# Split instead of whole weights in a gated layer, with Silu, deeper weight buffers and another order of convolution taps

## The edit

- The six whole blocks of forget gate and queries are split; whole stay the first two and the four of the output gate.
- Seven raw places for four, five split places for four, with the order of the loads at the start kept; the scratch for dynamic DMAs is set to 1,024 bytes.
- ScalarE's Silu takes the place of a Sigmoid and a multiplication on VectorE: in the four SwiGLU layers, on the output gate, and after the convolution's layer norm.
- The taps go round-robin over the channel groups, by two tables (`ahead`, `behind_lo`), and eight of them come after `ho_sum`.
- On TensorE the memory key block 4 comes ahead of the convolution's transposes, not behind them. On VectorE one more split stands behind the gating product of the heads. Three memsets go from VectorE to GpSimd.

```diff
-RAW = 4
-RING = 4
+RAW = 7
+RING = 5
-WHOLE = [FIRST["ab_in"] + n for n in (0, 1, *range(10, 16), *range(20, 24))]
+WHOLE = [FIRST["ab_in"] + n for n in (0, 1, *range(20, 24))]
...
-                        nc.scalar.activation(sg[:, t, 0:w], PB[t][:, 0:w], ACT.Sigmoid, scale=scale).then_inc(f_sg, 1)
+                        nc.scalar.activation(sg[:, t, 0:w], PB[t][:, 0:w], ACT.Silu, scale=scale).then_inc(f_sg, 1)
...
-                def gated(n):
-                    for t in range(2):
-                        dve.wait_ge(f_sg, 12 * f + 2 * n + t + 1)
-                        times(sg[:, t, :], PB[t][:, :], t, sg[:, t, :]).then_inc(f_z, 1)
...
-            taps, made, comes = [0] * CC, [0] * CC, (0, 9, 17, 27)
+            taps, made, comes = [0] * CC, [0] * CC, (0, 7, 15, 23)
-                    c = c[1] if len(c) > 1 and c[0] == last[0] else c[0]
+                    c = min(c, key=lambda i: (i == last[0], taps[i]))
...
-            beside = (0, 6, 0, 7, 4, 4, 6, 5, 6, 6, 7, 6, 6, 1, 6, 6, 3, 10, 5, 0)
+            ahead = (0, 0, 0, 2, 3, 2, 3, 2, 3, 0, 0, 0, 3, 0, 0, 0, 0, 0, 6, 5)
+            behind_lo = (0, 5, 2, 0, 3, 0, 3, 0, 0, 6, 4, 5, 0, 4, 4, 0, 0, 7, 0, 0)
...
             masked_scores()
-            conv_taps(4)
+            conv_taps(9)
...
-                silu(h)
                 if h >= 2:
                     blk()
-                conv_taps(7 if h < 2 else 6)
-            conv_taps(CC * CV_K)
-            blk()
-            blk()
-
+                conv_taps((8, 8, 5, 14)[h])
             dve.wait_ge(ho_sum, 1)
             nc.vector.tensor_scalar(rv[:, 0:2 * HG_HEADS], PB[0][:, 0:2 * HG_HEADS], 1.0 / P, RMS_EPS, ALU.mult, ALU.add
                                     ).then_inc(var_ready, 1)
+            conv_taps(CC * CV_K)
+            blk()
             dve.wait_ge(conv_ps, 1)
...
                 mark(nc.vector.tensor_tensor(ho[:, h, :], ho[:, h, :], hg[:, h, :], ALU.mult))
+            blk()
             mem_blocks(2, 3)
...
             ins.then_inc(ho_sum, 1)
+            mem_blocks(1, 4, 5)
             for c in range(CC):
                 pe.wait_ge(conv_done, c + 1)
                 for t in range(2):
                     ins = nc.tensor.transpose(PB[2 + t][:, c * P:(c + 1) * P], conv[:, c, t * P:(t + 1) * P], ident)
             ins.then_inc(conv_ps, 1)
-            mem_blocks(1, 4, 5)
             pe.wait_ge(ho_da, HG_HEADS)
```

More of the change, by code:

```diff
@@ L44 @@
 BLK = TILES * P
-RAW = 4
-RING = 4
+RAW = 7
+RING = 5
 FFN_BLOCKS = 3 * FJ
 AHEAD = 2
+LATER = RAW - 4
 WARM = 10
@@ L344, in build @@
         kend_t, _ = region(s3, 2, 512)
-        sig_g = kv_mem[:, 3, 4 * S:8 * S].rearrange("p (a b) -> p a b", b=S)
         hg, at = region(at, HG_HEADS, S)
@@ L348, in build @@
         ho = ag
-        conv_sig_buf = hq
         state = [xs[:, 4 * k:4 * k + 4, 1, :].rearrange("p c (n v) -> p c n v", v=P) for k in range(2)]
@@ L373, in build @@
         mem_in, p_in, prm_in, cst_in, out_done, ones_set = sems("mem_in p_in prm_in cst_in out_done ones_set")
-        f_sg, f_z, f_h, f_t, f_hh, f_hl = sems("f_sg f_z f_h f_t f_hh f_hl")
+        f_sg, f_h, f_t, f_hh, f_hl = sems("f_sg f_h f_t f_hh f_hl")
         xt_ready, xt_ps, ss_ready, rs_ready, dg_ready, rb_ps, rb_ready = sems(
@@ L397, in build @@
             "sc_ps sc_ready kend_ps kend_tr ds_ps st_ready ho_ps ho_sq ho_sum rooted ho_da ho_dd ho_bc")
-        g_sig, g_silu, hy_f, hy_hi, hy_lo = sems("g_sig g_silu hy_f hy_hi hy_lo")
-        conv_done, conv_ps, conv_stat, conv_na, conv_nd, conv_t, conv_ln, cy_f, cy_hi, cy_lo = sems(
-            "conv_done conv_ps conv_stat conv_na conv_nd conv_t conv_ln cy_f cy_hi cy_lo")
+        g_silu, hy_f, hy_hi, hy_lo = sems("g_silu hy_f hy_hi hy_lo")
+        conv_done, conv_ps, conv_stat, conv_na, conv_nd, conv_t, conv_ln, cy_hi, cy_lo = sems(
+            "conv_done conv_ps conv_stat conv_na conv_nd conv_t conv_ln cy_hi cy_lo")
         xq_evac, xo_hi, xo_lo, late_in, pool_w, pool_ps, pool_hi, pool_lo, zt_ps = sems(
@@ L528, in _ @@
                     sp.dma_start(w_raw[:, k, :], w_d[k]).then_inc(raw_in[k], 16)
-            for b in range(RAW, NB):
-                if b in (RAW + 1, RAW + 2):
-                    h = b - RAW - 1
+            for b in range(4, NB):
+                if b in (5, 6):
+                    h = b - 5
                     sp.dma_start(xs[:, 4 * h:4 * h + 4, 0, :], x_d[:, 4 * h:4 * h + 4, :]).then_inc(x_in[h], 16)
-                if b == RAW + 3:
+                if b == 7:
                     sp.dma_start(ident, id_d).then_inc(prm_in, 16)
                     sp.dma_start(prm[:], prm_d).then_inc(prm_in, 16)
-                if b == 2 * RAW:
+                if b == 8:
                     sp.dma_start(mem_tok, mem_d).then_inc(mem_in, 16)
-                if b == 3 * RAW:
+                if b == 12:
                     sp.dma_start(cst[:], cst_d).then_inc(cst_in, 16)
-                if b in AHEAD_AT:
-                    l, free = AHEAD_AT[b]
+                if b - LATER in AHEAD_AT:
+                    l, free = AHEAD_AT[b - LATER]
                     sp.wait_ge(block_done, free)
@@ L544, in _ @@
                         sp.dma_start(ahead_raw[:, k, :], w_d[NB + AHEAD * l + k]).then_inc(ahead_in, 16)
-                if b in (FIRST["ffn3"] + 6, FIRST["ffn4"] + 6):
+                if b - LATER in (FIRST["ffn3"] + 6, FIRST["ffn4"] + 6):
                     l = 0 if b < FIRST["ffn4"] else 1
@@ L548, in _ @@
                     sp.dma_start(ln_rows, row_d[l]).then_inc(row_in, 16)
-                if b == FIRST["ffn3"] + 8:
+                if b - LATER == FIRST["ffn3"] + 8:
                     sp.wait_ge(block_done, FIRST["xa_q0"])
@@ L599, in _ @@
             root(("rms", 3), rs_tok[3], rs_var)
+            nc.gpsimd.memset(ub[:, :, 0:CV_K - 1], 0.0).then_inc(ones_set, 1)
+            nc.gpsimd.memset(go_on[:, :, :], 1.0).then_inc(ones_set, 1)
+            pool.wait_ge(ones_set, 4)
+            nc.gpsimd.memset(flat(go_on).rearrange("p (g s) -> p g s", s=HG_CHUNK)[:, :, 0:1], 0.0).then_inc(ones_set, 1)
             pool.wait_ge(hk_ready, 2)
@@ L908, in _ @@
                 part_hi(k)
+            for b in range(4, RING):
+                part_hi(b)
             token_ffn(0, FIRST["ffn1"])
@@ L1028, in _ @@
                 b = FIRST["ab_in"] + n
-                if not 12 <= n < 16:
-                    blk()
                 if n < 8 and n % 2:
@@ L1033, in _ @@
                     nc.scalar.activation(ag[:, n // 2, :], half(4 + n % 4, 0), ACT.Sigmoid).then_inc(ag_sig, 1)
+                if n == 12:
+                    act.wait_ge(f_ready, HG_HEADS)
+                    nc.scalar.activation(logf[:, :, :], logf[:, :, :], ACT.Ln).then_inc(logf_ready, 1)
+                blk()
                 if 8 <= n < 12:
@@ L1047, in _ @@
                     nc.scalar.activation(hq[:, n - 12, :], half(4 + n % 4, 0), ACT.Copy).then_inc(q_evac, 1)
-                if 13 <= n < 17:
-                    blk()
                 if n in (17, 19):
@@ L1054, in _ @@
                                          PB[4 + 2 * c][:, :].rearrange("p (t n) -> p t n", n=S), ACT.Copy).then_inc(v_copy, 1)
-                if n == 12:
-                    act.wait_ge(f_ready, HG_HEADS)
-                    nc.scalar.activation(logf[:, :, :], logf[:, :, :], ACT.Ln).then_inc(logf_ready, 1)
                 if n == 14:
@@ L1067, in _, with gate_silu @@
                 nc.scalar.activation(kend_t[:, t, :], PB[2 + t][:, :], ACT.Copy).then_inc(kend_tr, 1)
-            def gate_sigmoid(h):
+            def gate_silu(h):
                 done(FIRST["ab_g"] + h)
-                nc.scalar.activation(sig_g[:, h, :], half(6 + h % 2, h // 2), ACT.Sigmoid).then_inc(g_sig, 1)
-            gate_sigmoid(0)
+                nc.scalar.activation(hg[:, h, :], half(6 + h % 2, h // 2), ACT.Silu).then_inc(g_silu, 1)
+            gate_silu(0)
             for h in range(HG_HEADS):
                 if h < HG_HEADS - 1:
-                    gate_sigmoid(h + 1)
+                    gate_silu(h + 1)
                 else:
@@ L1096, in conv_norm @@
                 act.wait_ge(conv_t, c // 2 + 1)
-                nc.scalar.activation(conv_sig_buf[:, c, :], half(4 + c // 2, c), ACT.Sigmoid, scale=col("cv_g", c), bias=col("cv_lnb", c))
-                nc.scalar.activation(conv[:, c, :], half(4 + c // 2, c), ACT.Identity, scale=col("cv_g", c),
+                nc.scalar.activation(conv[:, c, :], half(4 + c // 2, c), ACT.Silu, scale=col("cv_g", c),
                                      bias=col("cv_lnb", c)).then_inc(conv_ln, 1)
@@ L1108, in _ @@
             for c in range(CC):
-                act.wait_ge(cy_f, c + 1)
-                nc.scalar.activation(x_hi[:, 4 + c, :], conv[:, c, :], ACT.Copy).then_inc(cy_hi, 1)
+                act.wait_ge(conv_ln, c + 1)
+                nc.scalar.activation(x_hi[:, 4 + c, :], conv[:, c, :], ACT.Copy, scale=1.0 / ALPHA).then_inc(cy_hi, 1)
             for n in range(6):
@@ L1364, in hidden @@
```

(34 more changed lines are left out.)

## The computation

```python
h = x @ w_in                                   # 1024 x 3072
q, f_pre, i_v, g, a, a_gate = jnp.split(h, ...)
f = lb + (1.0 - lb) * jax.nn.sigmoid(f_pre)
k = (1.0 - lb) * jax.nn.sigmoid(-f_pre)
o = hgrn2_chunked(heads(q), heads(k), heads(i_v), heads(jnp.log(f)))   # chunks of 32 tokens
o = o * lax.rsqrt(mean(square(o)) + RMS_EPS)
o = o * hg_norm_g * jax.nn.silu(g)

u = a * jax.nn.sigmoid(a_gate)
u = conv_general_dilated(u, cv_w, ...) + cv_b  # depthwise, causal, 31 taps, 512 channels
u = jax.nn.silu(layer_norm(u, cv_ln_g, cv_ln_b))
y = jnp.concatenate([o, u], axis=-1) @ w_out

def swiglu(u, w_gate, w_up, w_down):
    return (jax.nn.silu(u @ w_gate) * (u @ w_up)) @ w_down
```

## Baseline

| what | value |
|---|---|
| median of three runs | 1258.78 us (1258.38 to 1258.84) |
| the profiled execution's own time | 1258.92 us |
| its span | 1257.1 us |
| TensorE matmul busy | 1248.2 us (99%) |
| VectorE busy | 830.7 us (66%) |
| ScalarE busy | 660.3 us (53%) |
| share of TensorE in the chain that ended last | 95% |
| 16 DMA engines, weight queue | 51.8% |
| granted TensorE clock | 1.00 (2.4 GHz) |

### Profiler output for the unedited kernel

How to read it: one execution, slowest core, us unless ns; L and a number is a source line. 1 busy time by engine, 2 the same in 40 slices (tenths; PEclk the granted TensorE clock), 3 DMA queues, 4 the chain that set the end, 5 groups by cost and what they waited for, 6 DMA issues and landing times.

```text
span 1257.1 us, 16457 instructions
## 1 busy us (share of the span) xinstructions
PE 1248.2 (99%) x6446; PEld 1065.6 (85%) x6446; DVE 830.7 (66%) x1268; ACT 660.3 (53%) x999; POOL 29.2 (2%) x33
## 2 busy tenths in 40 slices
PE   9999999999999999999999999999999999999998
PEld 8888888888888888899999887888888887888886
DVE  6655666978767665677999665755557675755554
ACT  7544546667574444454526645644445654644443
POOL 0000000010000000000000000000002000000000
PEclk9999999999999999999999999999999999999999
DMA  9655556552355555554434543655554443656552
GB/s 355 213 185 184 186 185 197 167 169 84 126 179 185 189 185 187 184 170 151 149 100 155 213 133 128 231 194 185 184 188 164 168 151 96 223 186 199 184 187 65
DMA packets 62139, 218.92 MB, mean 174 GB/s; under 512 B 6640, under 2 KB 9968, under 8 KB 61552
## 3 DMA queue, kind: packets, MB, share of 16 engines
q1 hardware_dynamic: 61920, 217.63, 51.8%
q10 hardware_dynamic: 144, 0.26, 0.1%
HBM read 216.81 MB, written 1.05 MB: 173 GB/s over the span
## 4 chain that ended last, share of the span: by engine, by line
PE 95%; DVE 2%; ACT 1%; DMA 1%; issue 0%; DVEq 0%; ACTq 0%
PE bank L1992 26%; PE bank L1994 26%; PE bank L1993 26%; PE bank L2014 3%; PE bank L2031 2%; PE bank L2239 2%; PE bank L2032 1%; PE bank L2386 1%; PE bank L2347 1%; PE bank L2209 1%; DVE arena L1815 1%; PE bank L2358 1%; DVE w_lo L1173 1%; PE bank L2379 0%; PE bank L2341 0%; PE bank L2098 0%
## 5 line engine op out<-in xcount | busy, mean ns | idle before, releaser
L1173 DVE TENSOR_TENSOR w_lo<-w_raw,w_hi 128x1024 fp32r<-128x1024 f32 x382 | 466.7, 1226 | 330.2 <-ACT w_hi L628 328.8
L628 ACT ACTIVATE w_hi<-w_raw 128x1024 fp32r<-128x1024 f32 x382 | 403.2, 1059 | 441.4 <-PE bank L1994 411.7
L1992 PE MATMUL bank<-w_hi,x_hl 128*128 128x512 f32 (+2 forms) x912 | 353.9, 388 | 0.4 <-DVE x_hl L1195 0.4
L1994 PE MATMUL bank<-w_hi,x_hl 128*128 128x512 f32 (+2 forms) x912 | 349.6, 383 | 0.0
L1993 PE MATMUL bank<-w_lo,x_hl 128*128 128x512 f32 (+2 forms) x912 | 349.3, 383 | 0.0
L1994 PEld LDWEIGHTS bank<-w_hi,x_hl 128*128 128x128 f32 x912 | 171.4, 188 | 33.3
L1992 PEld LDWEIGHTS bank<-w_hi,x_hl 128*128 128x128 f32 x912 | 171.5, 188 | 32.9 <-DVE x_hl L1195 0.7
L1993 PEld LDWEIGHTS bank<-w_lo,x_hl 128*128 128x128 f32 x912 | 171.6, 188 | 32.1
L1992 PE MATMUL bank<-w_hi,h_hi 128*128 128x512 f32 (+1 forms) x364 | 142.4, 391 | 0.0
L1994 PE MATMUL bank<-w_hi,h_lo 128*128 128x512 f32 (+1 forms) x364 | 141.3, 388 | 0.0
L1993 PE MATMUL bank<-w_lo,h_hi 128*128 128x512 f32 (+1 forms) x364 | 141.2, 388 | 0.0
(11 more groups left out here) (324 smaller groups left out, 1457.2 us busy)
## 6 DMA issues: line engine op xcount, KB each, us to landing
w_raw<-weights_d SPq DMA_DIRECT2D x394, 512.0 KB, 3.3
arena<-weights_d SPq DMA_DIRECT2D x4, 512.0 KB, 6.4
arena<-ln_rows_d SPq DMA_DIRECT2D x2, 1024.0 KB, 7.6
arena<-late_d SPq DMA_DIRECT2D x1, 1056.0 KB, 6.2
arena<-first_d SPq DMA_DIRECT2D x2, 512.0 KB, 5.5
xs<-x_d SPq DMA_DIRECT2D x2, 512.0 KB, 8.0
kv_mem<-mem_d SPq DMA_DIRECT2D x1, 1024.0 KB, 9.3
out_d<-xs SPq DMA_DIRECT2D x4, 256.0 KB, 2.3
```

What stands on the lines that cost most here:

```text
L628: nc.scalar.activation(w_hi[:, slot(b), :], w_raw[:, b % RAW, :], ACT.Copy).then_inc(hi_ready, 1)
L1173: nc.vector.tensor_tensor(w_lo[:, slot(b), :], w_raw[:, b % RAW, :], w_hi[:, slot(b), :].bitcast(F32), ALU.subtract).then_inc(lo_ready, 1)
L1992: nc.tensor.matmul(out, wh, xh, start=start, stop=False, skip_group_check=True)
L1994: return nc.tensor.matmul(out, wl, xh, start=False, stop=stop, skip_group_check=True)
```

## On the chip

Change in run time: +0.2%.

The changed kernel takes 1261.22 us (median of 18 executions, 1260.86 to 1263.19) against 1258.84 us before (18 executions, 1258.38 to 1259.18): 2.4 us or 0.2% slower, ratio 1.002, 95% interval 1.0014 to 1.0027.

The account below looks back on a forecast made before the run. TensorE was taken to set the time nearly everywhere, with VectorE as full in the changed mixer. The 1258.8 us before, plus 0.5 in the mixer, less 0.9 in the SwiGLU layers, gave 1258.4 us, range 1254.8 to 1261.8.

Parts of the forecast that it names:

- 0.5 us lost in the mixer: Mixer's term of the sum: the saved 4.1 us mostly waited away, output product 1 us earlier to 2 us later; +0.5 us.
- 0.9 us won in the SwiGLU layers: Four SwiGLU layers: TensorE hardly waits, so 48 products removed from VectorE bring at most 1 us; -0.9 us in the sum.
- Six split blocks save 4.1 us of TensorE's time: Mixer, TensorE: a split block takes about 3.04 us, a whole one 3.72 us; six save 6 x 0.68 = 4.1 us.
- VectorE takes most of it back: Mixer: six splits add 7 us to a full VectorE, less what it sheds; one or two us more by the convolution's end.
- TensorE waits for the last taps, then about 2 us for the diagonals: Mixer's end: TensorE arrives before the taps end; the moved key block no longer covers the diagonals, about 2 us of wait.
- The extra places: Mixer, VectorE: the fifth split place lets one split move ahead of the full stretch; no cost at the start was named.

## Review

### Why the prediction was right and wrong

The forecast was 1258.4 us, that is no change or a trifle faster (0.5 us lost in the mixer, 0.9 us won in the SwiGLU layers), and the kernel took 1261.22 us, 2.4 us more than before. The main cause of the loss lies outside the mixer: the start and the end of the first layer, which the forecast put at nothing, lose 1.3 us, 1.0 of it in the first 37 us, where the fifth split place puts one more split, that waits for its load, ahead of the first Silu. The 0.9 us in the SwiGLU layers did not come either. In the mixer the change wins 4.0 us of TensorE's time by 667 us of the span and loses 4.6 us of it by 682 us, waiting for VectorE, which computes taps of the convolution and splits ahead of what TensorE needs: a net loss of 0.6 us, where 0.5 was forecast. The three differences (1.3, 0.9 and 0.1) are 2.3 us of the 2.8 us by which the forecast was off; the other 0.5 us is that the profiled executions stand 1.9 us apart and the medians 2.4.

Four runs bear this out. The changed kernel stood 2.4 us above the kernel before; with the chain to the first Silu put one split earlier it took 1259.94 us, 1.05 above, and with the start's loads held as well 1259.74 us, 0.85 above. With twelve taps of the convolution left out on VectorE and the key block put back behind the transposes it took 1258.13 us, 3.4 us less than with the key block put back alone.

- **Six split blocks save 4.1 us of TensorE's time: right in direction, too large by 0.8 us.** The forecast priced a whole block at 3.72 us, from its start to its last matmul's end. In a row the six took 20.53 us before the change, 3.42 us each, and 17.28 us split: 3.3 us saved. The heads' sums still came 4.0 us sooner, counted from the mixer's start, because a wait for VectorE that cost 0.8 us at 597.5 us also went; the sum of the two is near the forecast by luck. With the twelve whole blocks back, the kernel took 1264.20 us, 3.0 more than changed.
- **VectorE takes most of it back: right, and rather more than all.** The forecast put the output product between 1 us earlier and 2 us later, with 0.5 us later as the sum's term. It came 1.9 us later, of which 1.3 were brought in from the first layer, so the mixer's own balance was 0.6 us. The place is the stretch from the heads' sums to the low parts of the product's input: VectorE needed 8.46 us for it and now needs 13.03 us, for eight taps and two splits more. Over the longer stretch from the masked scores to the low parts the taps rose from 30 to 52, which is 8.0 us more (13.2 to 21.1), and the stretch grew from 40.4 us to 45.5 us.
- **TensorE waits for the last taps, then about 2 us for the diagonals (the heads' scales as diagonal matrices): the second half was right.** The diagonals' wait was 2.27 us. For the taps there was none that the profile shows: the memory key block, moved ahead of the transposes, covered it. Put back behind them, it left a wait of 2.2 us for the taps and the time at 1261.56 us. The two are one loss, seen at two places.
- **The removed products bring up to 0.9 us at the ends of the four SwiGLU layers: wrong, a step that failed.** They brought nothing. VectorE was busy 24.9 us less in all, yet the starts of TensorE's instructions in the second, third and fourth layer kept their distance to those of before within 0.1 us, and at the end of the first it grew by 0.3 us. The forecast said itself that TensorE waits hardly at all there; an upper bound of 1 us was then used in the sum as if it were a gain.
- **Nothing was said of the start: this is the step that failed most.** The extra places were counted only as room for VectorE in the mixer. A fifth split place means that every split in the program comes one earlier relative to the other work, also where the program is short of data. ScalarE's order set the first Silu behind block 8's split, which waited 1.68 us for its load, and the Silu came at 27.27 us where the sigmoid had come at 23.61. TensorE lost 1.0 us by 37 us of the span. Seven raw places added a little: the memory's 1 MB was issued at 11.08 us and the constants at 15.74 us, where they had gone out at 14.38 and 23.95, ahead of blocks that were needed sooner; holding the loads alone gave 0.3 us back, no more than the spread of the runs.

The Trainium skill's page "TensorE: Matmul & The Clock Gate", in its table of specifications, has ScalarE, VectorE and GpSimd as strict first-in first-out queues. The traces agree: an engine that waits for a late load holds all that stands behind it in its program, as ScalarE held the Silu for 1.68 us.

What stays open: why the end of the first layer loses another 0.3 us. It did not come with the start, for it is 0.28 us also with the start's order and loads put right. The traces show where it is: ScalarE's split ahead of the last part of the hidden values began 0.3 us later, counted from the work around it (180.03 us against 178.76, with 1.0 us brought in from the start), the high and low parts behind it came later by as much, and TensorE waited 0.16 us for the low part at 183.00 us. Why that split began later no run shows. Nor did any run put the taps alone back to their old places, so how much of the mixer's loss another order of taps would save is not measured.

### What to carry to other kernels

Before trading work from the fullest engine to the next one, look where in the program the second engine's work must move to make room: here six more splits went ahead of the scores and 22 taps went behind them, eight of them, with two splits, into the one stretch whose end TensorE waits for. A deeper ring of buffers is also a change of order: each split it brings forward moves ahead of something else, and at the start, where loads are late, that something can be the first result that TensorE needs. And a bound on what a step can bring at most is no term of a sum. When an order is moved and the wait only changes its name, the engine waited for is the bound.

### What the runs showed of the hardware that was not expected

In the middle of a kernel that is otherwise 99% busy, a wait of 2.3 us was followed by half clock. In the changed kernel TensorE had been at full clock, waited 2.27 us, did eight short matmuls, and then ran most of a key block with its matmuls 0.21 us apart where they stood 0.12 us apart before. The windows of that stretch (length, busy PE, PEld, DVE, ACT, POOL, then clock, DMA share, GB/s):

```profile
670.00:675.00 5.00, 3.30 (x29) 3.08 (x27) 4.93 (x13) 1.28 (x4) 0.81 (x2) 1.00 0.18 44
675.00:680.00 5.00, 4.43 (x26) 4.43 (x27) 4.93 (x11) 2.00 (x3) 0.55 (x1) 0.68 0.16 64
680.00:685.00 5.00, 4.49 (x27) 3.84 (x27) 5.00 (x11) 4.39 (x10) 0.00 (x0) 0.98 0.65 211
```

A clock of 0.68 is a mix of the two levels, 2.4 GHz and 1.2 GHz. The key block took 4.4 us (676.48 to 680.92) where it had taken 3.0 (676.58 to 679.55). It cost almost nothing, because TensorE then waited 0.51 us more for the low parts in any case. Filling the wait with matmuls of ones did not buy the clock back: it moved the idle time to the low parts, and in the profiled execution the clock fell behind that. Five of the eight executions had a mean clock below 1.000 and took 1.2 to 1.7 us more (1262.44 to 1262.87 us against 1261.17 to 1261.23 for the three at full clock). The Trainium skill, on the page "TensorE: Matmul & The Clock Gate", section "What's actually happening", says that the gate goes by how busy TensorE has been of late; the traces agree, in that each fall in the middle of the kernel stands behind a wait of 2.0 to 2.3 us. Not every such wait was followed by one: with the chain to the first Silu put one split earlier, TensorE waited 2.27 us for the diagonals and 1.99 us for the low parts, and the clock stayed at full speed behind both.
